# Router logits taken from the residual sum, and low parts of weights at other places of VectorE's order

## What was changed

The logits of a tile are computed from the sum y before the norm: TensorE turns `res` half by half as soon as it is added (`turn_y`), and multiplies it with w_router * g. GpSimd makes w_router * g and w_router * b and sums their chunks, one matmul with ones sums over partitions (`weight_sums`), and VectorE forms mean * sum(w g) - y w g, times rstd, less sum(w b), on 16 columns, which is minus the logits. TensorE's order in the output projection is a new one. The normalised tile goes into tiles of its own (`cen`) for the first four tiles. Units 0 and 1 of the first G's low parts move into the loop over tiles, unit 2 behind the index table, unit 3 behind the first turned rows; the gates' table is made after the U low parts of tile 0, its matmuls stand after the U matmuls of tile 0, and all D low parts of tile 0 come ahead of G of tile 1. In every iteration ScalarE's `rows` stands last, and VectorE makes the first turned rows of the next tile ahead of D's unit 1. The filling matmuls (`keep_busy`) become 18 and 19 (11 and 16 before). Buffers at the end of SBUF move. The diff, cut to its core:

```diff
         inner("U", 0, range(4))
+        pe.wait_ge(s_vals, 2)
+        for n in range(2 * NT):
+            last = nc.tensor.matmul(psum[7][:, 0:3 * MAX_TILES], hot[:, n, :], gate_vals[:, n].rearrange("p a b -> p (a b)"),
+                                    start=(n == 0), stop=(n == 2 * NT - 1))
+        last.then_inc(s_gslots, 1)
         count = iterate(pe, iteration)
...
             if not last:
                 high("G", t + 1)
-            rows(t - 1)
             high("D", t, (0, 1))
             if not last:
                 x_high(t + 1, 0)
+            rows(t - 1)
         x_high(0, 0)
...
         def iteration(t, last):
             x_low(t, 1)
             hidden(t - 1)
-            if first_iteration(t):
-                low_part("D", 0, (0, 1))
-                h_low(0)
-                low_part("D", 0, (2, 3))
-            else:
+            if not first_iteration(t):
                 low_part("D", t - 1, (2, 3))
-                h_low(t - 1)
+            h_low(t - 1)
             low_part("U", t)
             if not last:
                 low_part("G", t + 1)
-            low_part("D", t, (0, 1))
+            low_part("D", t, (0,))
             if not last:
                 x_low(t + 1, 0)
+            low_part("D", t, (1,))
         def gate_slot(j):
             return psum[7][:, j * MAX_TILES:(j + 1) * MAX_TILES]
-        low_part("U", 0, (0,))
         x_low(0, 0)
         x_low(0, 1)
-        low_part("U", 0, (1, 2, 3))
+        g0_low(3)
+        low_part("U", 0)
+        gate_values()
+        low_part("D", 0)
         low_part("G", 1)
...
-            sp.dma_start(wr_sb[:], w_router.rearrange("(c p) n -> p c n", p=P)).then_inc(s_rt, 16)
+            sp.dma_start(wr_sb[:].rearrange("p (h j) n -> p h (j n)", h=2),
+                         w_router.rearrange("(h p j) n -> p h (j n)", h=2, p=P)).then_inc(s_rt, 16)
+            for i, v in enumerate((ln1_g, ln1_b)):
+                sp.dma_start(gb_col[:, i, :].rearrange("p (h j) -> p h j", h=2),
+                             v[0].rearrange("(h p j) -> p h j", h=2, p=P)).then_inc(s_rt, 16)
...
             front_o_part = front_pe(pe)
-            def turn_x1(t):
-                pe.wait_ge(s_x1, t + 1)
+            def turn_y(t, hf):
+                pe.wait_ge(s_y, 12 + 2 * t + hf + 1)
                 pe.wait_ge(s_bias, 2 * DT)
-                wait(pe, s_x1e, 2 * (t - 1))
+                wait(pe, s_x1e, 2 * (t - 2) + hf + 1)
                 if t == 1:
                     pe.wait_ge(s_otl, DT)
                     pe.wait_ge(s_ptl, DT)
-                for hf in range(2):
-                    bank = psum[X1_BANKS[t % 2][hf]]
-                    for j in range(4):
-                        c = 4 * hf + j
-                        last = nc.tensor.transpose(bank[:, j * P:(j + 1) * P], res[:, t, c * P:(c + 1) * P], ident[:])
-                    last.then_inc(s_x1t, 1)
+                bank = psum[X1_BANKS[t % 2][hf]]
+                half = res[:, t, hf * HW:(hf + 1) * HW].rearrange("p (m j) -> p j m", j=4)
+                for j in range(4):
+                    last = nc.tensor.transpose(bank[:, j * P:(j + 1) * P], half[:, j, :], ident[:])
+                last.then_inc(s_x1t, 1)
+
+            def weight_sums():
+                pe.wait_ge(s_rt, 64 + 5)
+                pe.wait_ge(s_consts, 1)
+                pe.wait_ge(s_otl, DT)
+                nc.tensor.matmul(psum[2][:, NT * NE:(NT + 2) * NE], ones_f[:], wr_sum[:, 0, :], start=True,
+                                 stop=True).then_inc(s_log, 1)
             def logits(t):
                 pe.wait_ge(s_x1e, 2 * t + 2)
-                pe.wait_ge(s_rt, 32)
-                pe.wait_ge(s_y, 12)
                 for c in range(KD):
-                    last = nc.tensor.matmul(psum[2][:, t * NE:(t + 1) * NE], x1T[t % 2][:, c, :], wr_sb[:, c, :],
+                    last = nc.tensor.matmul(psum[2 + t % 2][:, t * NE:(t + 1) * NE], x1T[t % 2][:, c, :], wr_gb[:, c, 0:NE],
                                             start=(c == 0), stop=(c == KD - 1))
                 last.then_inc(s_log, 1)
-            for k in range(16, 18):
-                front_o_part(k, 0, 12)
-            turn_x1(0)
+            turn_y(0, 0)
+            turn_y(0, 1)
+            front_o_part(16, 0, 12)
+            turn_y(1, 0)
+            turn_y(1, 1)
+            front_o_part(17, 0, 12)
+            weight_sums()
+            logits(0)
+            turn_y(2, 0)
             for t in range(3, NT):
                 front_o_part(12 + 2 * t, 0, 12)
+                turn_y(t - 1, 1)
+                if t == 3:
+                    logits(1)
                 front_o_part(13 + 2 * t, 0, 12)
-                logits(t - 3)
-                turn_x1(t - 2)
-            turn_x1(NT - 2)
-            logits(NT - 3)
-            turn_x1(NT - 1)
-            logits(NT - 2)
+                turn_y(t, 0)
+                logits(t - 1)
+            turn_y(NT - 1, 1)
             logits(NT - 1)
                     nc.tensor.matmul(psum[6][:], wh_["G"][0][:, 0:P], wh_["G"][0][:, 0:FF], start=True, stop=True)
             pe.wait_ge(s_hi["G"], 1)
-            keep_busy(11)
+            keep_busy(18)
             pe.wait_ge(s_member, 1)
...
             last.then_inc(s_slots, 1)
-            keep_busy(16)
-            pe.wait_ge(s_vals, 2)
-            for n in range(2 * NT):
-                last = nc.tensor.matmul(psum[7][:, 0:3 * MAX_TILES], hot[:, n, :],
-                                        gate_vals[:, n].rearrange("p a b -> p (a b)"), start=(n == 0), stop=(n == 2 * NT - 1))
-            last.then_inc(s_gslots, 1)
+            keep_busy(19)
             experts_pe(pe)
...
                     nc.scalar.activation(wh_[X][i][:], raw[X][i][:], ACT.Copy).then_inc(s_hi[X], 1)
             act.wait_ge(s_zst, 32)
-            def x1_turned(t):
-                for hf in range(2):
-                    act.wait_ge(s_x1t, 2 * t + hf + 1)
-
-                    wait(act, s_log, t - 1)
-                    nc.scalar.activation(x1T[t % 2][:, 4 * hf:4 * hf + 4, :],
-                                         psum[X1_BANKS[t % 2][hf]][:].rearrange("p (c n) -> p c n", c=4),
-                                         ACT.Copy).then_inc(s_x1e, 1)
+            def y_turned(t, hf):
+                act.wait_ge(s_x1t, 2 * t + hf + 1)
+
+                if t >= 2:
+                    act.wait_ge(s_log, t)
+                nc.scalar.activation(x1T[t % 2][:, 4 * hf:4 * hf + 4, :],
+                                     psum[X1_BANKS[t % 2][hf]][:].rearrange("p (c n) -> p c n", c=4),
+                                     ACT.Copy).then_inc(s_x1e, 1)
             def x1_scaled(t):
                 act.wait_ge(s_x1, t + 1)
                 if t >= 2:
                     act.wait_ge(s_stored[t % 2], 16 * (t // 2))
-                nc.scalar.activation(ax[t % 2][:], res[:, t, :], ACT.Copy, scale=ALPHA).then_inc(s_ax, 1)
-
-            for t in range(4):
-                x1_turned(t)
-                if t == 3:
-                    x1_turned(4)
-                x1_scaled(t)
-                if t < 3:
+                nc.scalar.activation(ax[t % 2][:], x1_tile(t), ACT.Copy, scale=ALPHA).then_inc(s_ax, 1)
+
+            for hf in range(2):
+                y_turned(0, hf)
+            for t in range(1, NT):
+                y_turned(t, 0)
+                if t < NT - 1:
+                    x1_scaled(t - 1)
+                y_turned(t, 1)
+                if t < 4:
                     act.wait_ge(s_o, 12)
-                    high0("G", (t,))
+                    high0("G", (t - 1,))
+            x1_scaled(NT - 2)
+
+            act.wait_ge(s_rexp, 1)
+            nc.scalar.activation(sg[:], sg[:], ACT.Exp).then_inc(s_rexp, 1)
             act.wait_ge(s_o, 24)
             high0("G", (3,))
-            x1_turned(5)
-            x1_scaled(4)
-            act.wait_ge(s_log, NT)
-            nc.scalar.activation(sg[:], psum[2][:, 0:NT * NE].rearrange("p (t e) -> p t e", t=NT), ACT.Exp,
-                                 scale=-1.0).then_inc(s_rexp, 1)
...
+
+            def router_weights():
+
+                pool.wait_ge(s_rt, 64)
+                pool.wait_ge(s_ot, DT)
+                nc.gpsimd.memset(ones_f[:], 1.0)
+                for i in range(2):
+                    nc.gpsimd.tensor_tensor(wr_gb[:, :, i * NE:(i + 1) * NE], wr_sb[:],
+                                            gb_col[:, i, :].unsqueeze(2).to_broadcast([P, KD, NE]), ALU.mult).then_inc(s_rt, 1)
+                pool.wait_ge(s_rt, 64 + 2)
+                nc.gpsimd.tensor_tensor(wr_sum[:], wr_gb[:, 0:4, :], wr_gb[:, 4:8, :], ALU.add).then_inc(s_rt, 1)
+                pool.wait_ge(s_rt, 64 + 3)
+                nc.gpsimd.tensor_tensor(wr_sum[:, 0:2, :], wr_sum[:, 0:2, :], wr_sum[:, 2:4, :], ALU.add).then_inc(s_rt, 1)
+                pool.wait_ge(s_rt, 64 + 4)
+                nc.gpsimd.tensor_tensor(wr_sum[:, 0, :], wr_sum[:, 0, :], wr_sum[:, 1, :], ALU.add).then_inc(s_rt, 1)
+
```

(142 more changed lines are left out.)

## What the kernel has to compute

```python
x = layer_norm(ALPHA * x + mix, ln1_g, ln1_b)      # ((y - mean) * rsqrt(var + eps)) * g + b
scores = sigmoid(x @ w_router)                     # 1024 x 16
# the best of 4 groups, the two best experts in it, gates from their scores
for e in range(16):
    h = silu(x @ w_gate[e]) * (x @ w_up[e])        # 1024 x 512 each
    y = y + gates[:, e:e+1] * (h @ w_down[e])      # 512 x 1024
x = layer_norm(ALPHA * x + y, ln2_g, ln2_b)
```

## Where the time went without the edit

| what | value |
|---|---|
| time, median of 3 runs | 792.22 us (792.11 to 793.13) |
| the profiled execution's own time | 793.97 us |
| its span in the profile | 791.9 us |
| busy over the span: TensorE, VectorE, ScalarE | 739.6 (93%), 581.1 (73%), 483.8 us (61%) |
| last output product ends, VectorE's add behind it starts | 417.43 us |
| first step of VectorE on the router's scores (line 2346) | 429.79 us |
| granted clock of TensorE, 417.4 to 424.0 and 424.0 to 429.5 us | 1.00 and 0.58 |
| mean DMA share, 448 to 454, 454 to 460, 460 to 466, 466 to 472, 472 to 477 us | 0.55, 0.68, 0.02, 0.79, 0.92 |
| mean DMA share, 482 to 720 us | 1.02 to 1.03 |
| first load of the up weights of tile 2 issued | 471.87 us |

### One profiled run, no edit

The page is one execution under the profiler, slowest core; times in us unless marked ns, Lnnn a source line. Parts: engine busy times, 40 slices in busy tenths (PEclk is TensorE's granted clock), DMA queues, the critical chain, the costliest instruction groups (busy, mean ns, idle before and its releaser), DMA issues.

```text
span 791.9 us, 12710 instructions
## 1 busy us (share of the span) xinstructions
PE 739.6 (93%) x3844; PEld 614.2 (78%) x3844; DVE 581.1 (73%) x974; ACT 483.8 (61%) x874; POOL 269.8 (34%) x292
## 2 busy tenths in 40 slices
PE   4999989998999699999999899999999999999984
PEld 3898878887888477777788677888877777777862
DVE  6965354556554766686677889998998888888757
ACT  3334354556554656675045267887878888888635
POOL 3132356556654243334421114232222222222111
PEclk9999999999999879999997999999999999999998
DMA  9724310222024863202835759999999999999863
GB/s 342 250 104 134 119 54 27 81 67 67 2 95 155 286 246 120 94 27 80 297 137 200 284 177 392 392 381 388 385 364 382 379 383 365 391 380 375 287 212 159
DMA packets 71484, 179.35 MB, mean 226 GB/s; under 512 B 11687, under 2 KB 28071, under 8 KB 71444
## 3 DMA queue, kind: packets, MB, share of 16 engines
q1 hardware_dynamic: 66692, 166.34, 55.5%
q0 software_dynamic: 4752, 12.51, 6.4%
HBM read 153.20 MB, written 30.42 MB: 232 GB/s over the span
## 4 chain that ended last, share of the span: by engine, by line
PE 57%; DMA 20%; DVE 12%; ACT 5%; issue 3%; POOL 2%; SPq 1%; DVEq 0%; ACTq 0%; POOLq 0%
PE bank L648 33%; DMA rawG<-in_w_gate 16%; PE bank L1774 3%; PE bank L1776 3%; PE bank L1775 3%; DVE eGl L1929 2%; DMA dv_l<-dv_low 2%; PE bank L783 2%; PE bank L1797 1%; PE bank L1796 1%; PE bank L1795 1%; PE bank L2154 1%; ACT eGh L1859 1%; DVE eUl L1929 1%; DVE eDl L1929 1%
## 5 line engine op out<-in xcount | busy, mean ns | idle before, releaser
L1929 DVE TENSOR_TENSOR eDl<-rawD,eDh 128x1024 fp32r<-128x1024 f32 x68 | 80.2, 1220 | 12.6 <-ACT eDh L1859 12.4
L1268 POOL TENSOR_SCALAR me<-me,mrec 128x512 f32<-128x512 f32 (+1 forms) x48 | 64.8, 1354 | 55.9 <-DVE mrec L1447 55.8
L1929 DVE TENSOR_TENSOR eUl<-rawU,eUh 128x1024 fp32r<-128x1024 f32 x68 | 78.8, 1220 | 2.7 <-ACT eUh L1859 2.7
L1929 DVE TENSOR_TENSOR eGl<-rawG,eGh 128x1024 fp32r<-128x1024 f32 x64 | 75.5, 1221 | 6.1 <-ACT eGh L1859 5.1
L2052 POOL DMA_INDIRECT acc_rows<-yg,idx_s x16 | 29.7, 1859 | 133.6 <-ACT yg L1884 133.6
L1859 ACT ACTIVATE eGh<-rawG 128x1024 fp32r<-128x1024 f32 x64 | 65.9, 1059 | 7.6 <-DMA rawG<-in_w_gate 7.1
L1859 ACT ACTIVATE eDh<-rawD 128x1024 fp32r<-128x1024 f32 x64 | 64.0, 1056 | 0.0
L1774 PE MATMUL bank<-eGh,xgT_h 128*128 128x512 f32 x136 | 56.0, 412 | 8.6 <-DVE xgT_l L1934 7.4
L1859 ACT ACTIVATE eUh<-rawU 128x1024 fp32r<-128x1024 f32 x64 | 62.9, 1052 | 0.0
L1774 PE MATMUL bank<-eUh,xgT_h 128*128 128x512 f32 x136 | 54.6, 401 | 0.0
L1776 PE MATMUL bank<-eGl,xgT_h 128*128 128x512 f32 x136 | 53.3, 392 | 0.0
(11 more groups left out here) (345 smaller groups left out, 2186.0 us busy)
## 6 DMA issues: line engine op xcount, KB each, us to landing
rawG<-in_w_gate SPq DMA_DIRECT2D x68, 512.0 KB, 15.6
rawU<-in_w_up SPq DMA_DIRECT2D x68, 512.0 KB, 12.3
rawD<-in_w_down SPq DMA_DIRECT2D x68, 512.0 KB, 13.6
wb_raw<-in_w_in SPq DMA_DIRECT2D x8, 512.0 KB, 4.7
wo_raw<-in_w_o SPq DMA_DIRECT2D x8, 512.0 KB, 7.4
xln_rows<-res SPq DMA_DIRECT2D x6, 512.0 KB, 3.8
dqk_high<-st_h SPq DMA_DIRECT2D x8, 384.0 KB, 2.3
dqk_low<-st_l SPq DMA_DIRECT2D x8, 384.0 KB, 3.3
```

Of the source, the lines that this page charges most:

```text
L1268: nc.gpsimd.tensor_scalar(e, e, mrec[:, g % NSB:g % NSB + 1], None, ALU.mult).then_inc(m_p, 1)
L1929: nc.vector.tensor_tensor(wl_[X][i][:], raw_of(X, t, i)[:], f32(wh_[X][i][:]), ALU.subtract).then_inc(s_lo[X], 1)
```

## Timing with the edit

Slower: a run takes 0.86% more time than it did.

| | kernel before | changed kernel |
|---|---|---|
| median | 792.51 us (791.64 to 795.28, 6 runs) | 799.51 us (797.67 to 801.77, 6 runs) |
| ratio | | 1.0086, 95% interval 1.0066 to 1.0106 |
| the profiled execution's own time, and its span | 793.97, 791.9 us | 798.13, 796.3 us |
| busy: TensorE, VectorE, ScalarE | 739.6, 581.1, 483.8 us | 741.9, 581.8, 483.0 us |
| first step of VectorE on the router's scores | 429.79 us | 429.75 us |

The change made the kernel slower by 0.86%. The engines have nearly the same work; the two profiled executions differ by 4.4 us in span, the medians by 7.0, so the traces can place a bit over half of the loss.

A forecast was written before the change was run, and what follows sets the result against it. Limits in turn: TensorE, the router's chain on VectorE, from about 480 us the weight stream on the DMA engines. The 1.7 us won early is eaten by later up low parts; 792.2 - 1.8, cautiously 790.6 us, range 787.8 to 793.2.

The forecast's parts named there:

- The router: Path to VectorE's first router step: 12.4 us before, less 4.6 and 7.1, so the router starts 0.7 us earlier.
- The first gather: First gather, 4.58 us beside eight gate loads: five of them now come after it, put at 1 us gained.
- The up low parts of tile 1: Start of the stream on VectorE: these parts start about 2.45 us later after the gather, eating the 1.7 us won.
- The stream of weights: Down weights of tile 1 load 8 us earlier, so the stream fills at the same time as before, within 1 us.
- The end of the stream: After the last gate unit, the new order on ScalarE and VectorE brings TensorE's next tile 1.8 us forward.
- The losing side that the prediction named: Later up low parts push the whole stream by 2.5 us, gather and tail give nothing: 794.0 us; slower had chance 0.12.

## Looking back

### Why the prediction was wrong

It said 790.6 us, a little faster; 799.5 us was measured.

The main cause of the slowdown is two moved pieces of work together, of about equal size: the four down low parts of tile 0, which VectorE now makes ahead of the rows of tile 1, and the scaling of expert rows, which ScalarE now does at the end of its iteration. With both put back the ratio to the kernel before was 1.0006 (0.9985 to 1.0027), where the whole change had 1.0086. With the down parts alone put back it was 1.0046, with the scaling alone put back 1.0051, so each is worth 0.40 to 0.45% beside the other.

For the down parts the trace shows how. The change moved a gate low part, one more up low part and the gates' values behind the first turned rows (the gathered rows of tile 0, transposed), which used up the 3.42 us that VectorE had idle there, and put the four down low parts (4.54 us) on top, ahead of the rows that TensorE needs for tile 1. TensorE stood still for 5.09 us, its granted clock was 0.51 in the stretch after, and the request for the next weights came at 477.24 instead of 471.87 us. The same early down parts in the kernel before, where the gap was still free, gave 0.9993.

For the scaling only the times show it. In the changed kernel the tiles follow a loop of gathered rows, scaled rows, scatter and next gather, 18.2 us a turn; but the same order alone in the kernel before had this pace too and cost nothing measurable (1.0007), and in the traces the weight stream takes 256.1 us with the scaling last and with it put back. Why it costs some 0.4% in the changed kernel stays open. Open too is why twenty filling matmuls in TensorE's wait, with both moves left in, gave 1.0052: in their trace the up low parts of tile 1 came as late as without them (475.81 against 475.83 us).

Step by step:

- The router was to start 0.7 us earlier. It started at 429.75 against 429.79 us. The sum took the last tile's logits at 1.69 us; they took 3.29, at a granted clock of 0.61. The term was mis-sized by 1.6 us; the last output product came 4.0 us later rather than 4.6. Nor did the router start earlier in the other traces: at 429.6 to 431.5 us in the five kernels with the new router, where the last tile's logits took 2.33 to 3.44 us, and at 427.0 to 429.8 in the three with the old one.
- The first gather was to take 1 us less, as fewer weight loads stand beside it. It took 5.43 instead of 4.58 us, though the DMA share from 442 to 448 us was 0.42 against 0.76 before. That step fails; in the traces the first gather took 4.58 to 5.43 us with the new router and 4.36 to 4.58 with the old one, and what lengthened it was not found.
- The up low parts of tile 1 were to come 2.45 us later after the gather. From the first turned rows to these parts it was 20.93 us before (449.47 to 470.40) and 25.50 after (450.33 to 475.83), 4.57 us more. This is the step that failed most. Of the 2.45 us, 2.4 were two gate low parts, so the down parts stood at nothing, as work that only changes places. In the trace one of the two gate low parts ran ahead of the first turned rows, for which VectorE still idled 4.08 us, and the other fell, with an up low part and the gates' values, into the idle 3.42 us (1.1 + 1.1 + 1.3). The down parts set the rows of tile 1 back by 4.56 us (17.75 against 13.19), and behind these rows nothing came back: from the hidden rows of tile 0 to the up low parts it was 6.29 us before (464.11 to 470.40) and after (469.54 to 475.83), as VectorE now idled 4.66 us for TensorE. The sum counted VectorE's own durations only, and let TensorE's gate matmuls of tile 1 run at once and at full clock. Nine of them ran 0.43 us apart instead of 0.23, 1.8 us in all.
- The stream of weights was to fill at the same time, because the down weights of tile 1 load early. They did load early, and that gave back about 2 us (256.1 against 258.3 us from tile 1 to tile 15). But the next load could not be asked for before the up low parts were made, so the DMA share fell to 0.29 from 472 to 477 us. An early load repaid 2 of the 7.2 us by which tile 1 was late.
- The end of the stream was to gain 1.8 us. From the hidden rows of tile 15 to the end of the span it was 50.6 us before (791.9 - 741.28) and 50.1 after (796.3 - 746.24): 0.5 us. This term was mis-sized by 1.3 us, and even the 0.5 is not clear of the spread: in the eight traces of this case the piece takes 50.1 to 51.9 us, with ScalarE's scaling last 50.1 to 51.4. The same order of ScalarE that was to bring the 1.8 us cost 0.40% by the times, beside down parts put back (1.0046 against 1.0006).

The profiled executions add up: 7.2 us late at the hidden rows of tile 1 (0.9 by the longer gather, 4.6 by the later rows, some 1.8 by the slow matmuls), less 2.2 in the stream, less 0.5 at the end is 4.5, and the spans differ by 4.4. The other 2.6 us between the medians lie in executions without a trace.

The losing side that the prediction named, the stream pushed by late up low parts, was the right one for one half of the loss; it gave it 2.5 us behind the gather where 4.6 were due. For the other half, the order of ScalarE, it named a gain and no cost.

### What to carry to other kernels

A gap on an engine can be sold once: when several pieces of work are moved into it, add up their durations against the idle time that the trace shows, and look at who waits for the first instruction behind them. If that is TensorE, look at its clock too: here a wait of 5.09 us was followed by nine matmuls at half speed, 1.8 us more. Bringing a load forward helps only while the next load in the queue can follow it; otherwise the DMA engines go idle a little later.

### What the runs showed of the hardware

- After an idle time of 5.09 us TensorE came back at the lower of its two levels (1.2 GHz): nine matmuls of 512 columns 0.43 us apart, then 0.23 us at 2.4 GHz. Shorter waits went both ways: after 2.19 us ahead of the rows of tile 3 the next matmuls ran 0.43 us apart (granted clock 0.71, in the kernel with the down parts put back), after 2.08 us ahead of tile 1 they ran at full clock (1.00, in the kernel before with the down parts first). The Trainium skill, page "TensorE: Matmul & The Clock Gate", section "Wait — 56ns, not 53.3ns?", states 426.7 ns and 215.7 ns from start to start for 512 columns. The trace agrees on the first; at full clock it shows 0.227 us (477.03 to 482.02 us, 22 steps).
- One program doesn't repeat to 0.3% here: the kernel before took 789.91 to 798.89 us in 30 executions on one chip. The span went with the mean granted clock: the three executions at 0.973 spanned 793.8 to 796.4 us, the two at 0.981 spanned 787.8 and 789.3. With some ten executions of each changed kernel the interval of a ratio was still 0.2% to either side.
- Busy is not the same as fast: in the kernel before TensorE was busy for all of the 5.5 us from 424.0 to 429.5, with the logits of two tiles (32 matmuls of 16 columns), and the granted clock of that stretch was 0.58.
